# First feed-forward layer: gate and up products of two token groups as seven block products of sums

## What was changed

For the pairs 1 to 10, the products of groups 0 and 1 with the two blocks of a pair (gate, and likewise up) are a product of 2 by 2 blocks: two blocks of features, two halves of the 1024 inputs, two groups of tokens. They are now seven block products of 12 matmuls, M1 to M7, of sums of weights (S1 to S4) and sums of operands (T1 to T4), in place of eight. Group 2 keeps its plain products, in halves a1, a2, b1, b2. The sums of operands are made once, in the room of the residual, which is stored to DRAM ahead of it and read back at the end of the layer. The sums of weights are made by VectorE for each section (a pair's gate or a pair's up), in the raw buffers, after the low parts of the plain halves are taken. VectorE and ScalarE join the seven products to the four outputs. Weights lie in SBUF in a ring of eight half blocks; a pair of gate or up blocks is loaded when the low part of the last sum of the section before is taken, and the down blocks are loaded in two halves through one raw buffer, the second when the low parts of the first are taken.

```diff
+
+SECTIONS = [(q, what) for q in range(1, FFN_PAIRS) for what in ("gate", "up")]
+
+
+def section_pieces(n, q, what):
+
+    downs = [("down", q - 1, j) for j in range(4)] if what == "gate" else []
+    return [("A11", n), ("A12", n), ("A21", n)] + downs + [(x, n) for x in ("A22", "S2", "S1", "S3", "S4")]
+
+
+PIECES = sum((section_pieces(n, q, what) for n, (q, what) in enumerate(SECTIONS)), []) + [("down", FFN_PAIRS - 1, j) for j in range(4)]
+PIECE_AT = {x: n for n, x in enumerate(PIECES)}
+PIECE_SLOTS = (1, 2, 0, 3)
+RING = 2 * len(PIECE_SLOTS)
+
+
+def piece_before(n):
+
+    return n - RING + (len(PIECES) - 2 <= n) * RING // 2
+
+
+def piece_place(n):
+    return (n + (len(PIECES) - 2 <= n) * RING // 2) % RING
+
+
+
...
+LAST_USE = {"A11": "a1", "A12": "a2", "A21": "b1", "A22": "M4", "S2": "M6", "S1": "M5", "S3": "M7", "S4": "M3"}
+SUM_TILES = 6
 KEY_BLOCKS = LC + 1
 
...
 
     G = GROUPS
 
-    rest = [(f, g) for f in range(2, FC) for g in range(G)]
-    order = [(0, 0), (0, 1), (1, 0), (1, 1), (0, 2), (1, 2)] + rest
-    gate_order = [(0, 0), (1, 0), (0, 1), (1, 1), (0, 2), (2, 0), (1, 2)] + rest[1:]
-    up_order = [(0, 0), (1, 0), (0, 1), (1, 1), (0, 2), (1, 2)] + rest
+    first_order = [(0, 0), (0, 1), (1, 0), (1, 1), (0, 2), (1, 2)]
+    order = first_order + [(2 * q + j, g) for q in range(1, FFN_PAIRS) for j, g in ((0, 0), (0, 2), (1, 2), (1, 0), (1, 1), (0, 1))]
...
         squares = sb("ffn_squares", [P, DC * GW])
         space = (squares[:], sb("ffn_rstd", [P, GW])[:])
+        tile_of = lambda n: squares[:, n * GW:(n + 1) * GW]
+        m1_kept_in, m5_kept_in, u2_in, u3_in, joined_in = (tile_of(n) for n in range(5))
+        hidden_rows = [hidden[:, 0:TOKENS], squares[:, 5 * GW:5 * GW + TOKENS]]
+        sum_tile = lambda name, n, dtype: nc.alloc_sbuf_tensor_at(name, [P, CC, GW], dtype, offset=c.y_at + 4 * n * CC * GW)[:]
...
+        halves_of = lambda block: (block[:, 0:CC, :], block[:, CC:DC, :])
+        (A11, A12), (A21, A22), down_raw = (halves_of(c.raw[r]) for r in (2, 0, 1))
+        raw_of = {"A11": A11, "A12": A12, "A21": A21, "A22": A22, "S1": A22, "S3": A21, "S2": A11, "S4": A12}
+
+        def piece_raw(n):
+            x = PIECES[n]
+            return down_raw[x[2] % 2] if x[0] == "down" else raw_of[x[0]]
+
+        def piece_in(w, n):
+            return halves_of(w[PIECE_SLOTS[piece_place(n) // 2]])[n % 2]
...
+            x = PIECES[piece_before(n)]
+            if x[0] == "down":
+                eng.wait_ge(down_done, down_at[x[1], CC - 1 if x[2] < 2 else DC - 1, G - 1] + 1)
+            else:
+                eng.wait_ge(part_done, PART_AT[LAST_USE[x[0]], x[1]] + 1)
+
+        def piece_low(eng, n):
+            eng.wait_ge(piece_hi, n + 1)
+            eng.tensor_tensor(piece_in(c.w_lo, n), piece_raw(n), piece_in(c.w_hi, n).bitcast(F32), ALU.subtract).then_inc(piece_lo, 1)
...
+        T1, T3, T2, T4 = range(4)
+        B11, B21, B12, B22 = (c.acc[:, a:b, c.groups[g]] for g in range(2) for a, b in HALVES)
...
+            eng.wait_ge(operand_sum_hi, n + 1)
+            eng.tensor_tensor(sum_lo[i], sum_f32[i], sum_hi[i].bitcast(F32), ALU.subtract).then_inc(done, 1)
+
+        SUM_HIGH_ORDER = (T4, T2, T1, T3)
 
...
-            for n in range(3, BLOCKS):
-                stream.load(sp, n)
+            def park(g):
...
+
+            def load_pair(n):
+                q, what = SECTIONS[n]
+                view = t[f"w_ffn_{what}"][0].rearrange("(k p) f -> p k f", p=P)
+                for j, (r, landed) in enumerate(((2, first_block_landed), (0, second_block_landed))):
+                    if n:
+                        sp.wait_ge(piece_lo, PIECE_AT["S4", n - 1] + 1)
+                    elif j:
+                        stream.wait(sp, block_at["gate", 1])
+                    sp.dma_start(c.raw[r][:], view[:, :, (2 * q + j) * P:(2 * q + j + 1) * P]).then_inc(landed, 16)
+
+            def load_downs(q):
+                rows = t["w_ffn_down"][0][2 * q * P:(2 * q + 2) * P, :].rearrange("(j p) n -> p j n", p=P)
+                for part in range(2):
+                    if part:
+                        sp.wait_ge(piece_lo, PIECE_AT["down", q, 1] + 1)
+                    elif q:
+                        sp.wait_ge(piece_lo, PIECE_AT["down", q - 1, 3] + 1)
+                    else:
+                        stream.wait(sp, block_at["up", 1])
+                    dst = c.raw[1][:].rearrange("p (j k) n -> p j (k n)", j=2)
+                    sp.dma_start(dst, rows[:, :, part * CC * P:(part + 1) * CC * P]).then_inc(down_landed, 16)
+
+            stream.load(sp, block_at["up", 1])
+            load_pair(0)
+            for g in range(LATE_GROUP):
+                park(g)
+            sp.wait_ge(late_residual, len(HALVES))
+            park(LATE_GROUP)
+            load_downs(0)
+            load_pair(1)
+            for q in range(2, FFN_PAIRS):
+                load_pair(2 * q - 2)
+                load_downs(q - 1)
+                load_pair(2 * q - 1)
+            load_downs(FFN_PAIRS - 1)
+            sp.wait_ge(piece_lo, PIECE_AT["S4", LAST] + 1)
+            stream.load(sp, KEY_AT)
+            stream.load(sp, KEY_AT + 1)
+            sp.wait_ge(piece_lo, len(PIECES))
+            stream.load(sp, KEY_AT + 2)
+            sp.wait_ge(part_done, len(PARTS))
+            sp.wait_ge(parked, 16 * G)
+            for g in range(G):
+                sp.dma_start(c.y[:, :, c.groups[g]], c.parked[:, group_columns(g)].rearrange("p (k n) -> p k n", n=c.widths[g])).then_inc(returned[g], 16)
             sp.wait_ge(down_done, len(down_tiles))
             sp.dma_start(k.w_pair[:], t["w_uq_rope"]).then_inc(k.w_pair_landed, 16)
             sp.dma_start(k.pages[:], t["pages"]).then_inc(k.index_landed, 16)
...
-                flat = [[w[s][:].rearrange("p k n -> p (k n)")[:, cut] for s in slots] for w in (c.w_hi, c.w_lo)]
+                elif n == 1:
+                    pe.wait_ge(gate_scaled, 2)
+                cut = slice(m % CC * P, (m % CC + 1) * P)
+                flat = [[piece_in(w, x).rearrange("p k n -> p (k n)")[:, cut] for x in pair] for w in (c.w_hi, c.w_lo)]
                 split_product(pe, bank_of_down(n)[:, 0:c.widths[g]], lambda k: flat[0][k], lambda k: flat[1][k],
                               lambda k: hid_hi[:, k, c.groups[g]], lambda k: hid_lo[:, k, c.groups[g]], 2).then_inc(down_done, 1)
+
+            def part(name, n, weights, x_hi, x_lo, bank, first=True):
+                p = PIECE_AT[weights, n]
+                pe.wait_ge(piece_lo, p + 1)
+                w_hi, w_lo = piece_in(c.w_hi, p), piece_in(c.w_lo, p)
+                for k in range(CC):
+                    pe.matmul(bank, w_hi[:, k, :], x_hi[:, k, :], start=(first and k == 0), stop=False)
...
+            def second_part(n):
+                if n:
+                    pe.wait_ge(u3_set, n)
+                else:
+                    pe.wait_ge(hidden_set, at[1, 0] + 1)
+                part("M2", n, "A12", *operand(1, 0), wide(bank_b))
+
+            def late_part(n, j, half):
+                q, what = SECTIONS[n]
+                if half == 0:
+                    if what == "up":
+                        pe.wait_ge(gate_scaled, 2 * q + j + 1)
+                    elif n:
+                        pe.wait_ge(hidden_set, at[2 * q - 2 + j, LATE_GROUP] + 1)
+                    elif j == 0:
+                        pe.wait_ge(gate_scaled, 1)
+                    else:
+                        pe.wait_ge(hidden_set, at[1, LATE_GROUP] + 1)
+                part(("a1", "a2", "b1", "b2")[2 * j + half], n, ("A11", "A12", "A21", "A22")[2 * j + half], *operand(half, LATE_GROUP), late_bank(j), first=(half == 0))
+
+            def rest_of_parts(n):
+                if n == 0:
+                    pe.wait_ge(silu_done, at[1, 1] + 1)
+                    pe.wait_ge(sum_lo_dve, 1)
+                else:
+                    pe.wait_ge(joined, len(JOINS) * (n - 1) + JOINS[1, 0])
+                part("M4", n, "A22", sum_hi[T4], sum_lo[T4], wide(bank_d))
+                if n == 0:
+                    pe.wait_ge(hidden_set, at[1, 1] + 1)
+                    pe.wait_ge(sum_lo_dve, 2)
+                else:
+                    pe.wait_ge(joined, len(JOINS) * n)
+                part("M6", n, "S2", sum_hi[T2], sum_lo[T2], wide(bank_c))
+                pe.wait_ge(m1_kept, n + 1)
+                if n == 0:
+                    pe.wait_ge(sum_lo_pool, 1)
+                part("M5", n, "S1", sum_hi[T1], sum_lo[T1], wide(bank_a))
+                pe.wait_ge(joined, len(JOINS) * n + JOINS[0, 0])
+                if n == 0:
+                    pe.wait_ge(sum_lo_pool, 2)
+                part("M7", n, "S3", sum_hi[T3], sum_lo[T3], wide(bank_b))
+                pe.wait_ge(u2_set, n + 1)
+                part("M3", n, "S4", *operand(1, 1), wide(bank_c))
 
             gate(0, 0)
             up(0, 0, sum_at(0, CC))
...
             up(0, LATE_GROUP, sum_at(2, CC))
-            gate(2, 0)
-            gate(1, LATE_GROUP)
```

(247 more changed lines are left out.)

172 lines of the change are left out of this document (142 added, 30 removed).

## What the kernel has to compute

```python
def swiglu_ffn(h, wg, wu, wd):
    return (jax.nn.silu(h @ wg) * (h @ wu)) @ wd

for layer in range(DEPTH):                      # DEPTH = 2, D_MODEL = 1024, D_FF = 2816
    ...                                         # convolution mixer (layer 0), latent attention (layer 1)
    yp = yp + rmsnorm(op, mix_post_gain[layer])
    fp = swiglu_ffn(rmsnorm(yp, ffn_pre_gain[layer]), w_ffn_gate[layer], w_ffn_up[layer], w_ffn_down[layer])
    yp = yp + rmsnorm(fp, ffn_post_gain[layer])
```

## Where the time went without the edit

| | |
|---|---|
| median of 3 runs | 1438.89 us |
| the runs | 1437.67, 1438.89, 1519.04 us |
| the profiled execution's own time | 1438.91 us |
| its span on the slowest core | 1436.7 us (cores 1432.1 to 1436.7) |
| PE busy, share of the span | 1394.0 us, 97%, 9026 matmuls |
| PEld | 1340.4 us, 93% |
| DVE (VectorE) | 649.3 us, 45% |
| ACT (ScalarE) | 395.0 us, 27% |
| POOL (GpSimd) | 397.4 us, 28% |
| granted TensorE clock, cores | 0.995 to 0.998 |

### Its profile

How to read it: one execution, slowest core, us unless ns; L and a number is a source line. 1 busy time by engine, 2 the same in 40 slices (tenths; PEclk the granted TensorE clock), 3 DMA queues, 4 the chain that set the end, 5 groups by cost and what they waited for, 6 DMA issues and landing times. The chain is left out here.

```text
span 1436.7 us, 21349 instructions; the slowest of 8 cores (1432.1 to 1436.7 us)
## 1 busy us (share of the span) xinstructions
PE 1394.0 (97%) x9026; PEld 1340.4 (93%) x9026; DVE 649.3 (45%) x931; ACT 395.0 (27%) x633; POOL 397.4 (28%) x215
## 2 busy tenths in 40 slices
PE   6999999999999999999999999999999898999998
PEld 6999999998999999999999999999998786579998
DVE  6899997237852313131314232332326945313112
ACT  6335325336721111202020202121124534221001
POOL 0579964512021212213031303031242630000000
PEclk9999999999999999999999999999999999999999
DMA  7102130621121212121120202020211329028890
GB/s 204 53 30 33 45 89 1 180 70 30 38 66 29 60 30 59 30 60 46 43 70 19 74 30 74 16 74 16 74 45 35 96 83 289 7 90 290 286 299 18
DMA packets 80693, 114.37 MB, mean 80 GB/s; under 512 B 9108, under 2 KB 67352, under 8 KB 75608
## 3 DMA queue, kind: packets, MB, share of 16 engines
q1 hardware_dynamic: 80168, 107.78, 25.7%
q0 software_dynamic: 432, 5.24, 1.1%
HBM read 111.01 MB, written 1.99 MB: 79 GB/s over the span
## 5 line engine op out<-in xcount | busy, mean ns | idle before, releaser
L353 POOL TENSOR_TENSOR w_lo<-w_raw,w_hi 128x1024 fp32r<-128x1024 f32 x78 | 193.9, 2486 | 623.4 <-ACT w_hi L348 623.3
L67 PE MATMUL gate_bank<-operand_hi,w_hi 128*128 128x344 f32 (+1 forms) x560 | 179.3, 320 | 5.0 <-issue 2.8
L68 PE MATMUL gate_bank<-operand_lo,w_hi 128*128 128x344 f32 (+1 forms) x560 | 179.6, 321 | 0.0
L69 PE MATMUL gate_bank<-operand_hi,w_lo 128*128 128x344 f32 (+1 forms) x560 | 179.2, 320 | 0.0
L67 PE MATMUL up_bank<-operand_hi,w_hi 128*128 128x344 f32 (+1 forms) x536 | 171.5, 320 | 0.0
L68 PE MATMUL up_bank<-operand_lo,w_hi 128*128 128x344 f32 (+1 forms) x536 | 171.3, 320 | 0.0
L69 PE MATMUL up_bank<-operand_hi,w_lo 128*128 128x344 f32 (+1 forms) x536 | 170.9, 319 | 0.0
L1611 DVE TENSOR_TENSOR summed<-summed,down_bank 128x344 f32<-128x344 f32 (+1 forms) x224 | 114.5, 512 | 93.5 <-PE down_bank L69 93.5
L1474 ACT CAST hidden_hi<-hidden 128x344 fp32r<-128x344 f32 (+1 forms) x66 | 31.6, 479 | 411.7 <-DVE hidden L1590 411.7
L67 PE MATMUL proj<-operand_hi,w_hi 128*128 128x344 f32 (+1 forms) x432 | 138.9, 322 | 0.3 <-POOL w_lo L353 0.3
L68 PE MATMUL proj<-operand_lo,w_hi 128*128 128x344 f32 (+1 forms) x432 | 138.0, 319 | 0.0
(11 more groups left out here) (389 smaller groups left out, 2923.4 us busy)
## 6 DMA issues: line engine op xcount, KB each, us to landing
w_raw<-in_conv_blocks SPq DMA_DIRECT2D x27, 512.0 KB, 6.2
w_raw<-in_w_ffn_gate SPq DMA_DIRECT2D x22, 512.0 KB, 5.5
w_raw<-in_w_ffn_up SPq DMA_DIRECT2D x22, 512.0 KB, 4.9
w_raw<-in_w_ffn_down SPq DMA_DIRECT2D x22, 512.0 KB, 3.7
w_gate<-in_own_gate_tiled SPq DMA_DIRECT2D x11, 1024.0 KB, 7.5
w_up<-in_own_up_tiled SPq DMA_DIRECT2D x11, 1024.0 KB, 11.1
w_down<-in_own_down_tiled SPq DMA_DIRECT2D x11, 1024.0 KB, 13.4
summed<-in_w_o_tiled SPq DMA_DIRECT2D x1, 4096.0 KB, 20.3
```

What stands on the lines that cost most here:

```text
L67: pe.matmul(out, w_hi(k), x_hi(k), start=(n == 0), stop=False)
L68: pe.matmul(out, w_hi(k), x_lo(k), start=False, stop=False)
L69: mm = pe.matmul(out, w_lo(k), x_hi(k), start=False, stop=(n == chunks - 1))
L353: pool.tensor_tensor(self.c.w_lo[s][:], self.c.raw[r][:], self.c.w_hi[s][:].bitcast(F32), ALU.subtract).then_inc(self.lo_set, 1)
```

## Expected

The prediction took TensorE to bound the feed-forward loop. Its terms, -37.5 + 22 + 6 + 3 = -6.5 us, led it to forecast 1431 us, range 1406 to 1452.

## Timing with the edit

The edit cost 3.4% of the run time.

The changed kernel took 1490.55 us (median of four; three of them 1489.1 to 1491.1), the kernel before 1440.43 us beside it; the ratio is 1.0344, 95% interval 1.0292 to 1.0395. On the slowest core the span grew from 1436.7 to 1489.1 us, 52.4 us, though 240 matmuls are gone.

The account below looks back on a forecast made before the run.

Parts of the forecast that it names:

- the saved matmuls: Feed-forward loop on TensorE: 12 of 96 matmuls dropped in each of 20 sections, 240 x 0.156 = 37.5 us, all on the path.
- room for the added work: VectorE in the feed-forward loop: with the added sums and joins it goes to about 31 us of 60, fitting by volume.
- The chain: Up section of a pair: from keeping M5 through ScalarE, GpSimd, second down load and VectorE's sums to first add, about 17.5 us.
- TensorE's own way to the third tile: Each pair: with two down banks, TensorE has seven parts and two tiles to do during the chain, 15.0 us.
- The third down tile's wait: Loop: TensorE's third down tile waits about 2.5 us in each of nine pairs, 22 us back.
- The opening: First such section: operand sums, their high and low parts and the weight sums stand ahead of the first add, about 6 us.
- The end: Ahead of the last down tiles: the kept M5 waits behind a down load, about 3 us.
- the residual's return from DRAM: End of the layer: the residual's return hides behind the last down tiles, with no term in the sum.
- the loop's wait gone: Case in which the loop's chain hides wholly: 1407 us; no chance of its own given.

## Looking back

### Why the prediction was wrong

The forecast was 1431 us, a small gain; measured were 1490.55 us, a ratio of 1.0344.

The main cause of the slowdown: TensorE waits in every pair of hidden blocks, about 2.9 us ahead of the third tile of the down product for VectorE's first add, which empties the PSUM bank, and 0.9 us ahead of the second for the low part of a hidden row, and it runs at a lower clock behind the wait. It makes a pair 70.5 us, where with the waits reordered away it is 64.1. VectorE's add is late because it is the last link of a chain that goes in program order through ScalarE, GpSimd, a load and VectorE. With three casts of ScalarE moved ahead of one copy, and no work taken away, the pair fell to 65.1 us and the kernel to 1.0012 of the time before (1.004 by the spans); with the weight sums of VectorE moved among the adds, to 65.5 us and 1.0002 (1.006 by the shortest runs). Two more such places, at the layer's opening and its end, cost 18.6 and 14.5 us. With all of them reordered the span with the same seven products was 0.986 of that before (1416.1 against 1436.7 us; the ratio of the times was 0.9749).

Point by point:

- That the saved matmuls are worth 240 x 0.156 = 37.5 us was right in the loop: with all orders changed a pair fell by 3.6 us, of 3.75 expected. The whole span fell by 20.6 us, with waits left at the opening and the end.
- That VectorE has room for the added work was right: it was busy for 35 us of 64 in the loop that ran without waits.
- The forecast had a chain from ScalarE's copy of the product M5 out of PSUM, over casts, low parts, the second down load and the weight sums, to VectorE's first add, and it had the third down tile wait for it. That was right in every link. It gave the wait 2.5 us, and 2.9 were measured, but this is partly luck, as two errors nearly cancel. The chain was forecast at 17.5 us and took 19, from 696.5 to 715.7 us in the pair shown: the load took 4.2 us from the last low part to the cast, of 4.1 forecast, and the weight sums 2.87 of 2.7, but the two groups of three low parts with their casts took some 1.4 us more than forecast. TensorE's own way to the third tile was forecast at 15.0 us and took 16.1, with the wait ahead of the second tile in it.
- The step that failed is what such waits cost. The third down tile's wait was put into the sum at its own length, 22 us for nine pairs, with nothing for TensorE's clock behind it and no reason given for that. The measured cost was 57 us for nine pairs, 6.4 each: 2.9 of that wait, about 0.9 of a second one, at least 2.0 of slow clock, and about half a microsecond of hand-over and longer slow stretches that the rows do not part. Behind the wait at 645 us the granted clock was 0.50 for 5 us, the 1.2 GHz level, and the matmuls came 0.28 to 0.29 us apart, not 0.156; in other pairs it was 0.50 for some 3 us and then the 2.4 GHz level again. With the weight sums moved, which takes the 2.9 us wait away and leaves the other, a pair was 5.0 us shorter. The Trainium skill, in "TensorE: Matmul & The Clock Gate", section "HAM oscillation — how this bites in real kernels", tells of a loop that waits between bursts of matmuls and starts each of them slow; this trace agrees, with a mean clock of 0.95 over a pair, and 1.00 once the waits were no longer than 1.1 us. Length alone does not decide it, though: with all orders changed, one wait of 2.7 us had full clock behind it, and one of 2.0 us had 0.50.
- The second wait, of the second down tile for a hidden row's low part, was not in the sum. Its split stands in ScalarE's queue behind the cast that waits for the second down load, and VectorE's low parts are then slowed by GpSimd: the last took 1.59 us beside GpSimd's low parts of weights, 0.51 alone. The same made the opening's four weight sums 8.49 us beside two GpSimd operations, and 2.87 us once those were moved. The Trainium skill, in "SBUF — State Buffer", section "Who interferes with whom", says that a VectorE instruction with two SBUF inputs contends with a GpSimd instruction that reads SBUF. The trace agrees: 2.87 us of sums and 6.61 us of GpSimd, one after the other, would be 9.5, and side by side both were through after 8.6.
- The opening was forecast at 6 us and cost 18.6. VectorE's work there was counted, but two cross-waits were not: ScalarE stood in a cast for 6.2 us until a down load landed, with the split behind it that VectorE needed before its fourth operand sum; and the weight sums contended with GpSimd. With GpSimd's two operations moved TensorE's wait fell from 18.6 to 12.8 us, and with the order around the cast changed as well to 8.0.
- The end was forecast at 3 us and cost 14.5. The term was right in its cause (the copy of M5 behind a cast that waits for a load) and too small: ScalarE idled 8.0 us in that cast, VectorE's joins of the last hidden blocks followed it, and TensorE waited 9.3 us and then ran slow. With the two casts moved the span was 8.2 us shorter, in one run.
- That the residual's return from DRAM hides was right: from the last add to the end of the span there were 328.1 us, before 328.4.

The forecast change was -6.5 us and the span grew by 52.4, 59 us apart: 35 of them are the loop, some 12.6 the opening and some 11.5 the end. Two small slips in its arithmetic do not matter beside this: its own terms give -6.5 us from 1438.9, which is 1432.4 and not 1431; and with the loop's wait gone they give 1410.4 and not 1407, which leaves the end's 3 us out.

Open is what, besides a wait's length, decides whether the clock falls behind it; how the half microsecond of the loop and what is left at the opening (8.0 us with only the opening reordered) divide; and whether the second down load's own wait (one raw buffer for both halves) could be had away by another buffer, which was not tried.

### What to carry to other kernels

A change that takes work from the bounding engine and gives it to idle ones is priced by its longest chain in program order, not by busy shares: follow, from the last thing that the bounding engine made to the next thing that it needs, each engine's queue. In this loop a 2.9 us wait of TensorE cost 5.0 us, by the clock behind it, and waits of 0.9 us cost 1.0, so a chain that misses by 3 us is worth a reordering before anything else; look at the granted clock behind each wait, as its length does not settle it. A cast or copy that waits for a load should stand behind everything in its queue that is ready. Where VectorE and GpSimd both read two tiles from SBUF at the same time, count their times nearly one after the other, as they came here.

### What the runs showed of the hardware

- Each of the nine waits of TensorE of 2.9 us in the loop was followed by 3 to 6 us in which the matmuls came 0.28 us apart (17 to 24 in 5 us, not 32). With waits of at most 1.1 us in their place the granted clock stayed at 1.00 in all the windows of the loop. With all orders changed, a wait of 2.7 us at the opening left it at 1.00, and one of 2.0 us in the first pair was followed by 0.50.
- Four sums of 128x512 fp32 tiles on VectorE took 2.87 us alone and 8.49 us beside two GpSimd operations on SBUF tiles of 1376 columns (3.08 and 3.53 us; 3.13 and 3.16 away from the sums). Two GpSimd half blocks took 5.34 us beside VectorE's sums of operands, 2.54 alone.
